# Twelve products of a projection step, regrouped: eight with the weights' high halves, then four with their low halves

### What is the reference?

```python
h = _rms(x, g_norm1) * (1 + sc1) + sh1
proj = h @ w_in
...
merged = jax.nn.sigmoid(gl_a) * (y_a @ w_proj_mla) + jax.nn.sigmoid(gl_b) * (y_b @ w_proj_sb)
x = x + gt1 * (merged @ w_out)
h2 = _rms(x, g_norm2) * (1 + sc2) + sh2
gate, up = jnp.split(h2 @ w_ffn_in, 2, axis=-1)
x = x + gt2 * ((jax.nn.silu(gate) * up) @ w_ffn_out)
```

### What was edited?

In `tensor_gemm` a step first waits for `hi_ready` (ScalarE has written `w_hi` of this step) and makes the 8 products with `w_hi`, then waits for `raw_used` and makes the 4 products with `w_lo`. The number and the sizes of the products are the same. The other engines' instructions and waits are the same.

```diff
+                pe.wait_ge(hi_ready, (w + 1).value)
+                for k in range(2):
+                    for t in range(T):
+                        for part in range(2):
+                            pe.matmul(bank[t][:, :], g.lhs(part, g.k0 + 2 * s + k, t), w_hi[:, w % HI, k, :],
+                                      start=(s == 0 and k == 0 and part == 0), stop=False)
                 pe.wait_ge(raw_used, (w + 1).value)
                 for k in range(2):
                     for t in range(T):
-                        for n3, (part, weights) in enumerate(((0, w_hi[:, w % HI]), (0, w_lo[:, w % LO]),
-                                                              (1, w_hi[:, w % HI]))):
-                            mm = pe.matmul(bank[t][:, :], g.lhs(part, g.k0 + 2 * s + k, t), weights[:, k, :],
-                                           start=(s == 0 and k == 0 and n3 == 0),
-                                           stop=(s == g.S - 1 and k == 1 and n3 == 2))
+                        mm = pe.matmul(bank[t][:, :], g.lhs(0, g.k0 + 2 * s + k, t), w_lo[:, w % LO, k, :],
+                                       start=False, stop=(s == g.S - 1 and k == 1))
                 mm.then_inc(w_used, 1)
```

### What does the profiler show before the change?

The page is one execution under the profiler, slowest core; times in us unless marked ns, Lnnn a source line. Parts: engine busy times, 40 slices in busy tenths (PEclk is TensorE's granted clock), DMA queues, the critical chain, the costliest instruction groups (busy, mean ns, idle before and its releaser), DMA issues.

```text
span 2832.6 us, 33284 instructions
## 1 busy us (share of the span) xinstructions
PE 2642.2 (93%) x12265; PEld 2186.9 (77%) x12265; DVE 1701.6 (60%) x2223; ACT 1168.5 (41%) x1467; POOL 157.0 (6%) x220
## 2 busy tenths in 40 slices
PE   3999996959979999999999999988899999999998
PEld 2878886747768888888888888866878888888886
DVE  5877887776867765455445564465554454554444
ACT  2543334333334444444334544433554444444443
POOL 2211111101101100000000000000000000000000
PEclk9999998978989999999999999988999999999999
DMA  7978893744858876666555656630166666665654
GB/s 273 331 248 288 265 306 118 269 140 149 297 171 255 279 230 188 191 189 203 187 193 192 187 163 181 181 131 1 44 182 191 188 191 189 188 188 187 194 193 159
DMA packets 266668, 559.43 MB, mean 197 GB/s; under 512 B 22752, under 2 KB 24112, under 8 KB 265904
## 3 DMA queue, kind: packets, MB, share of 16 engines
q1 hardware_dynamic: 230576, 445.18, 50.4%
q0 software_dynamic: 29056, 104.87, 11.1%
q10 hardware_dynamic: 6912, 7.73, 0.8%
HBM read 555.60 MB, written 2.11 MB: 197 GB/s over the span
## 4 chain that ended last, share of the span: by engine, by line
PE 67%; DVE 3%; issue 0%; ACT 0%; ACTq 0%; DVEq 0%
PE ps L451 61%; PE ps L1341 1%; PE ps L1968 0%; PE ps L2118 0%; PE ps L2147 0%; PE ps L486 0%; DVE nst L2163 0%; DVE pb L2178 0%; PE ps L2121 0%; PE ps L2129 0%; DVE w_lo L420 0%; PE ps L1685 0%; PE ps L2149 0%; PE ps L268 0%; PE ps L568 0%
## 5 line engine op out<-in xcount | busy, mean ns | idle before, releaser
L420 DVE TENSOR_TENSOR w_lo<-raw,w_hi 128x1024 fp32r<-128x1024 f32 x846 | 1034.8, 1224 | 887.0 <-PE ps L451 820.6
L391 ACT ACTIVATE w_hi<-raw 128x1024 fp32r<-128x1024 f32 x846 | 892.2, 1062 | 1151.0 <-PE ps L451 545.2
L451 PE MATMUL ps<-w_hi,xt_hi 128*128 128x512 f32 x2496 | 987.9, 396 | 26.2 <-DVE w_lo L420 24.4
L451 PE MATMUL ps<-w_hi,xt_lo 128*128 128x512 f32 x2496 | 976.1, 391 | 0.0
L451 PE MATMUL ps<-w_lo,xt_hi 128*128 128x512 f32 x2496 | 976.0, 391 | 0.0
L451 PEld LDWEIGHTS ps<-w_hi,xt_hi 128*128 128x128 f32 x2496 | 471.2, 189 | 131.6 <-issue 23.5
L451 PEld LDWEIGHTS ps<-w_hi,xt_lo 128*128 128x128 f32 x2496 | 470.9, 189 | 100.1
L451 PEld LDWEIGHTS ps<-w_lo,xt_hi 128*128 128x128 f32 x2496 | 471.4, 189 | 94.7
L451 PE MATMUL ps<-w_hi,ht_hi 128*128 128x512 f32 x704 | 274.7, 390 | 0.0
L451 PE MATMUL ps<-w_hi,ht_lo 128*128 128x512 f32 x704 | 274.0, 389 | 0.0
L451 PE MATMUL ps<-w_lo,ht_hi 128*128 128x512 f32 x704 | 273.9, 389 | 0.0
(11 more groups left out here) (353 smaller groups left out, 1676.9 us busy)
## 6 DMA issues: line engine op xcount, KB each, us to landing
raw<-in_w_in SPq DMA_DIRECT2D x208, 512.0 KB, 4.6
raw<-in_w_ffn_in SPq DMA_DIRECT2D x176, 512.0 KB, 3.8
ada_raw<-in_w_ada POOLq DMA_DIRECT2D x144, 512.0 KB, 5.4
raw<-in_w_ffn_out SPq DMA_DIRECT2D x88, 512.0 KB, 4.4
raw<-in_w_gate SPq DMA_DIRECT2D x88, 512.0 KB, 3.7
raw<-in_w_up SPq DMA_DIRECT2D x88, 512.0 KB, 4.4
raw<-in_w_down SPq DMA_DIRECT2D x88, 512.0 KB, 3.6
raw<-in_w_out SPq DMA_DIRECT2D x64, 512.0 KB, 4.5
```

What stands on the lines that cost most here:

```text
L391: act.activation(w_hi[:, w % HI, :, :], raw[:, w % RAW, :, :], ACT.Copy).then_inc(hi_ready, 1)
L420: dve.tensor_tensor(w_lo[:, w % LO, :, :], raw[:, w % RAW, :, :], w_hi[:, w % HI, :, :].bitcast(F32), ALU.subtract).then_inc(raw_used, 1)
L451: mm = pe.matmul(bank[t][:, :], g.lhs(part, g.k0 + 2 * s + k, t), weights[:, k, :], start=(s == 0 and k == 0 and n3 == 0), stop=(s == g.S ...
```

### What were the times without the change?

| what | before |
|---|---|
| median of 3 runs | 2821.72 us (2818.88 to 2835.63) |
| the profiled execution, its own time | 2834.38 us |
| its span in the profile | 2832.6 us |
| TensorE busy (matmuls) | 2642.2 us, 93% |
| VectorE busy | 1701.6 us, 60% |
| ScalarE busy | 1168.5 us, 41% |
| DMA, mean over the span | 197 GB/s |
| mean granted TensorE clock | 0.969 of full speed |

### What happened to the run time?

New time over old: 0.9866, so faster.

The changed kernel took 2790.18 us (median of 4 runs, 2787.23 to 2798.21), the kernel before 2828.28 us in the runs beside it (2818.88 to 2835.63). The ratio is 0.9866, 95% interval 0.984 to 0.9891. The profiled execution spans 2787.1 us where the one before spanned 2832.6 us, 45.5 us less. The mean granted clock of TensorE was 0.980, before 0.969.

What follows compares the result with a forecast made beforehand. TensorE, busy for 93% of the span, was taken as the bound; 10 us at projection starts plus 5 us for waits inside, 15 us off 2821.7, gave about 2807 us, range 2793 to 2825 us.

Steps and rivals of the forecast that it cites:

- Steady steps unchanged: In steady steps, 2.72 us apart, both halves lie ready well ahead, so the change removes nothing.
- A second wait could empty TensorE's pipeline in each step: Mid-step gap of 0.16 us in each of 846 steps, 135 us, giving 2957 us; slower by over 1%: chance 0.05.
- Eight starts at 1.3 us, 10 us: At about eight separate projection starts, high products cover the low half's subtraction and hand-over: 1.3 us off each, 10 us.
- The sum of 15 us: Total idle time taken off TensorE: 10 us at projection starts plus 5 us inside projections, on the path setting the end.
- 5 us for waits inside: Estimated gain from TensorE's waits for the low half inside projections: 5 us in all.
- neighbours share one delay: Where load or VectorE is late, an earlier TensorE meets the same late step again, so 23 waits give under 30 us.

### Why was the prediction right in direction and wrong in size?

The forecast was 2807 us, 15 us under the 2821.72 us it started from, with a range down to 2793 us. The kernel took 2790.18 us, 38 us under the 2828.28 us of the kernel before in the runs beside it. The starting value was itself a short one: in the later runs the kernel before took 2832 to 2834 us, and the changed one 2793.82 us, 40 us less. From there the same sum would have missed by more, so that it missed its range by only 3 us is luck.

- **The main cause.** TensorE begins a step on the high halves while the low half is still missing. Idle time shrinks directly, and behind some of the shorter waits the granted clock no longer falls. Two profiles of the changed kernel show 36.0 and 38.0 us less outside the first attention: 20 to 21 us of idle time and 15 to 18 us of busy time for the same 12265 matmuls. Another 1.3 us of idle time come off at the projection that ends the attention stretch. With the new grouping but the old single wait the kernel took 2833.23 us against 2833.52 us (ratio 0.9995), so it is the earlier start and not the order of products.
- **Steady steps unchanged: right.** The last 246 steps took 680.72 us before and 680.73 us after.
- **A second wait could empty TensorE's pipeline in each step: rightly given little.** The first low product follows the last high one by 0.23 us, the normal distance.
- **Eight starts at 1.3 us, 10 us: right as waits.** In the example TensorE's wait went from 2.40 us to 1.14 us. At the eight starts where the high half now ends the wait, the waits fell from 26.1 to 15.9 us, by 1.28 us each.
- **The sum of 15 us: this step failed.** It was "about eight separate starts at 1.3 us, 10 us, and 5 us for waits inside", all priced as idle time. Two things were missing.
  - *Busy time, and with it the clock, had no term.* 15 to 18 us of busy time came off. Two stretches show the clock in it: in the steps with w_ukv TensorE's busy time fell from 23.98 to 19.62 us, at a granted clock of 0.83 before and 1.00 after. At the start of the second layer's feed-forward, after a wait of 3.23 us, products followed by 0.43 us (1.2 GHz), after one of 1.97 us by 0.23 us (2.4 GHz), and the 18 steps behind took 52.60 and 51.02 us with no idle time in either. With useless products filling the idle time at nine starts of the kernel before, and each real product still behind its low half, the kernel was 12.3 us faster by the medians (ratio 0.9956, 0.9939 to 0.9973) and 11.0 us by the profiles. There the steps with w_ukv took 23.42 us and not 27.70 us, with the same 3.7 us of idle time. That is gain without any earlier real work. How much of the 15 to 18 us is clock was not measured: each wait that vanishes also takes a few tenths of a us of recorded busy time with it.
  - *The other waits were priced too low*, on the argument that neighbours share one delay. The 15 waits beside those eight (three more starts and twelve inside projections) made 15.3 us before and 4.7 us after: 10.6 us, against 5 us forecast. The argument holds only while inner steps still wait for their low half: with the early start in first steps alone the inner waits grew from 10.7 to 15.0 us, and the kernel was shorter by 15.3 us outside the attention, 7.0 of it idle time. With the early start everywhere but in first steps it was shorter by 18.8 us there, 8.1 of it idle time. An inner wait is often long because VectorE is late: in one of the first projection of the kernel before, the high half was ready by 69.63 us, VectorE, busy with a rotary table, began the low half at 71.68 us, and TensorE started at 73.05 us, after 1.95 us of waiting. In the changed kernel the eight high products of that step ran meanwhile, and 0.34 us of the wait was left.
- **Not forecast, and not settled: the first attention.** Its code, the stretch from the last step with w_ukv to the first with w_proj_mla, is unchanged, yet it took 77.99 us in the profile before and 68.53 us in the one after. 1.3 us of that is the early start with w_proj_mla, 8.2 us is busy time. The same changed kernel showed 77.88 us in another execution, so the 8.2 us are not owed to the change in every run. It was short in four of the five profiled executions that start TensorE early, and long in the three others (the kernel before, the grouping alone, the filled idle time). The times of all runs point the same way: of the changed kernel's eight runs five took 2787 to 2792 us, the profiled one with the short form among them, and three 2796 to 2799 us, with the long form among them; of the 24 runs of the kernel before only three lie below 2822 us. That the change makes the short form more frequent is likely by this, but not shown; without it 36 to 38 us remain.

### What carries over to other kernels?

When an engine waits for two products of one source, of which one is ready earlier, order its work so that the part on the earlier one comes first and give each part its own wait; in this kernel's steady steps, where the waits are already met, that cost nothing, and at starts and around a busy helper engine it hid the later one. Give it to all steps: here an early start alone lost a part of its gain at the next step that still waited. Price an idle stretch of TensorE twice: the stretch itself, and the matmuls behind it, whose distance in the timeline (0.43 or 0.23 us here, read a few products on) tells whether it cost the clock. An idle time that cannot be removed may still be worth filling.

### What did the runs show of the hardware?

- 36 useless 128 x 128 by 128 x 512 products made this kernel 12.3 us faster by the medians, 11.0 us by the profiles. Behind two of the nine starts they stand at, the granted clock of the next stretch rose from 0.83 and 0.97 to 1.00.
- After a wait of 3.22 us, in the kernel with the grouping alone, the first three products were still 0.30 and 0.24 us apart and only later ones 0.43 us: the fall can come a few products behind the wait.
- The same stretch of the same program, 28 us of TensorE's idle time among 214 matmuls, ran at a granted clock of 0.83 in one execution and 0.72 in another and took 68.53 and 77.88 us. A difference of 9 us in such a stretch between two single profiles says nothing about a change.
- A wait that is already met, between two matmuls of one accumulation, left no gap: 0.23 us from 1464.11 to 1464.34, as from each product to the next.
